# Two edits to a one-core transformer kernel: where 8.9 MB of zeros are written from, and a ring of four decay slots cut to two

## The chip, the cores and the metric

One core of a Trainium2 chip runs the whole kernel in one launch. The metric is device time in microseconds (us). The engines are TensorE (PE, with its weight loads as PEld), VectorE (DVE), ScalarE (ACT), GpSimd (POOL) and SyncE (SP), which here only issues DMAs. Each engine runs its own instructions strictly in the order in which they were written; semaphores order the engines among each other.

## The reference

A first block (gated delta rule, causal attention, gated FFN) is followed by a second one of two layers on latent and context tokens; its odd layer uses the HGRN2 scan, and both layers end in a mixture of experts. What the change touches is this part of the scan, for 8 heads and 2 directions, in chunks of 64 tokens:

```python
g_end = gcum[:, :, -1]
k_end = kc * jnp.exp(g_end[:, :, None] - gcum)
chunk_states = jnp.einsum("bcshk,bcshv->bchkv", k_end, vc)
s_final, s_in = lax.scan(_carry_step, s0, (jnp.moveaxis(jnp.exp(g_end)[..., None], 1, 0),
                                           jnp.moveaxis(chunk_states, 1, 0)))
...
o_intra = jnp.einsum("bchls,bcshv->bclhv", att, vc)
o_inter = jnp.einsum("bclhk,bchkv->bclhv", qc * jnp.exp(gcum), s_in)
```

The experts compute, per token, `(silu(t @ wg) * (t @ wu)) @ wd` for two chosen experts. The kernel scatters the tokens to a DRAM table, `token_rows`, of 34 * 64 = 2176 rows of 1024 floats (8.9 MB), so that each expert finds its tokens in neighbouring rows. Rows that no token is sent to must hold zeros, so the table is zeroed once, ahead of the first scatter.

## The kernel before, in words

Everything is float32. The kernel is a sequence of stages. Each is a block of five programs, one for each engine, with its own semaphores; at its end all engines meet in a barrier, POOL clears the stage's semaphores one by one, and a second barrier lets the next stage begin (lines 162 to 168). No engine passes the end of a stage before every engine has finished its program of it, SP included.

Weights stream through a ring of six slots of 1 MB (`Feed`, line 171). SP loads a unit into a slot once TensorE's matmuls on the slot's last unit are done (`Feed.run`, line 208), and at the end of a stage it issues the first six units of the next plan (`run_ahead`, line 238). All these loads go through SP's one DMA queue, q1, at line 191. In most plans a unit has rows of 1 KB in DRAM (128 x 8 x 256 floats).

**The zeros.** `gated_hidden` (line 1399), the FFN's up-projections of the first block, has a POOL program: a memset of 4 KB per partition in the unused `o_b`, then 17 DMAs of 512 KB from there to `token_rows`, and a wait until all have landed (lines 1411 to 1416). They go through POOL's queue, q0. The mixture of experts waits for `rows_zeroed` at line 2527, in the second block.

**The scalars' stage.** `gdn_scalars` (line 1107) is an earlier, short stage between the attention and the two groups of the delta rule. Its SP program is `feed.run` alone: four loads of its own plan and six of the next one, each waiting for matmuls of the modulation (line 1101). The next stage, `turn` (line 295), starts with 16 transposes at line 307.

**The scan.** `hgrn2` (line 2752) is one stage. It runs over U = 16 steps n (head n // 2, direction n % 2) in a software pipeline. In step n:

- TensorE projects one tile (n even) or two (n odd) for step n + 4 (`beside(n)`, line 2793; line 3015), computes the chunk states of step n (lines 3049 and 3052), transposes and scores for step n + 1, and for even n the outputs of a head (lines 3062 to 3067). The projected tiles alternate between two PSUM banks, so a tile starts only when the tile before the last was copied out (`room`, line 2988).
- VectorE masks, makes the gates, products and sums of later steps, and last the running states of step n (`states(n)`, lines 2885 and 2888).
- ScalarE copies the turned keys (`copy_turned(n)`, lines 2950 and 2954), computes the five exponentials of step n + 2 (`exps(n + 2)`, lines 2936 to 2943), and only then copies TensorE's projected tiles out of PSUM (`evacuate`, lines 2919, 2921 and 2926), each behind a table load where the function changes. For odd n a head's output follows (line 2958).

The fifth exponential, line 2943, is that of `ge`, the decay of each chunk: 128 x 4 values in a ring of four slots, filled by VectorE at line 2847 and read by `states(n)` at line 2888. Before it overwrites a slot, ScalarE waits at line 2942 until `states(n - 4)` is done.

Of the kernel before, what the change touches and what calls it, by code (L numbers as in the profile page):

```python
# [23 lines left out]
ACT = mybir.ActivationFunctionType  # L24
AX = mybir.AxisListType

P = 128
D = 1024
DC = D // P
SEQ = 256  # L30
# [6 lines left out]
WIDE = 256  # L37
# [6 lines left out]
MOST_ROWS = (ITEMS + 2) * CAP  # L44
# [1062 lines left out]
def gdn_scalars(kit, u, w_ba, bias, alog, mem):  # L1107


    nc = kit.nc  # L1110
    new = lambda name: mem.enter_context(kit.sb(name, [P, 2, HEADS]))
    raw, beta, g, gc, egc, kbe, kdec = [new(n) for n in ("ba_a", "beta", "g", "g_sum", "g_exp", "beta_exp", "k_decay")]
    b0 = kit.bank[0][:, 0:32].rearrange("p (t n) -> p t n", t=2)
    sums = kit.bank[1][:, 0:16].rearrange("p (t n) -> p t n", t=2)
    totals = kit.bank[1][:, 16:24]
    cond, staged, chunks = kit.cond, kit.staged, MOD_CHUNKS[0]
    e, one, ln = [mem.enter_context(kit.sb(n, [P, 2, HEADS])) for n in ("sp_e", "sp_u", "sp_w")]
    with stage(nc, "cond_zeroed", "cond_ready", "used", "drained", "ba_ready", "beta_ready", "raw_ready", "abs_ready", "e_ready", "one_plus", "log_ready",
               "g_ready", "sums_ready", "copied", "exp_ready", "v") as (
            block, cond_zeroed, cond_ready, used, drained, ba_ready, beta_ready, raw_ready, abs_ready, e_ready, one_plus, log_ready, g_ready, sums_ready,  # L1120
            copied, exp_ready, vsem):
        @block.sync
        def _(sp):
            kit.feed.run(sp, used, [j + 1 for j in range(2 * len(chunks))])

        @block.tensor
        def _(pe):
            kit.wait_small(pe)
            for t in range(2):
                for k in range(DC):  # L1130
                    last = pe.matmul(b0[:, t, :], u[:, k, t * P:(t + 1) * P], w_ba[:, k, :], start=k == 0, stop=k == DC - 1)
            last.then_inc(ba_ready, 1)
            pe.wait_ge(cond_ready, 2)
            for b in chunks:
                if b == chunks[-1]:
                    pe.wait_ge(g_ready, 1)
                    pe.matmul(totals, kit.c("ones"), g[:, 0, :], start=True, stop=True)
                    pe.matmul(sums[:, 0, :], kit.c("tri_f"), g[:, 0, :], start=True, stop=True)
                    pe.matmul(sums[:, 1, :], kit.c("tri_f"), g[:, 1, :], start=True, stop=True).then_inc(sums_ready, 1)
                modulation_chunk(kit, pe, used, b, kit.bank[4 + b // 4])  # L1140

        @block.scalar
        def _(act):
            act.wait_ge(cond_zeroed, 1)
            act.activation(cond[:, :, 0], kit.cols("c_ctx_2", 0, 8), ACT.Silu).then_inc(cond_ready, 1)
# [12 lines left out]
            act.activation(kdec[:, 0, :], kdec[:, 0, :], ACT.Exp).then_inc(exp_ready, 1)  # L1158
            act.wait_ge(used, 8)
            act.copy(staged[:, 0, :], kit.bank[4][:, :]).then_inc(drained, 1)  # L1160
            act.wait_ge(used, 10)
            act.copy(staged[:, 1, 0:P], kit.bank[5][:, 0:P]).then_inc(drained, 1)

        @block.vector
        def _(dve):
            v = Signal(vsem)
            dve.memset(cond[:, :, :], 0.0).then_inc(cond_zeroed, 1)
            kit.wait_small(dve)
            dve.wait_ge(beta_ready, 1)
            dve.tensor_tensor(raw[:, :, :], b0[:, :, 8:16], bias[:, :].unsqueeze(1).broadcast_to([P, 2, 8]), ALU.add).then_inc(raw_ready, 1)  # L1170
            dve.wait_ge(e_ready, 1)
            dve.tensor_scalar(one[:, :, :], e[:, :, :], 1.0, None, ALU.add).then_inc(one_plus, 1)
            dve.wait_ge(log_ready, 1)
            v.link(dve, dve.tensor_scalar(one[:, :, :], one[:, :, :], 1.0, None, ALU.subtract))
            v.link(dve, dve.tensor_tensor(e[:, :, :], e[:, :, :], one[:, :, :], ALU.subtract))
            v.link(dve, dve.tensor_tensor(e[:, :, :], e[:, :, :], ln[:, :, :], ALU.add))
            v.link(dve, dve.scalar_tensor_tensor(raw[:, :, :], raw[:, :, :], 0.0, e[:, :, :], ALU.max, ALU.add))
            dve.wait_ge(e_ready, 2)
            dve.scalar_tensor_tensor(g[:, :, :], raw[:, :, :], -1.0, alog[:, :].unsqueeze(1).broadcast_to([P, 2, 8]),
                                     ALU.mult, ALU.mult).then_inc(g_ready, 1)  # L1180
            dve.wait_ge(sums_ready, 1)
            v.link(dve, dve.tensor_copy(gc[:, :, :], sums))
            dve.tensor_tensor(kdec[:, 0, :], totals, gc[:, 0, :], ALU.subtract).then_inc(copied, 1)
            dve.wait_ge(exp_ready, 1)
            v.by(dve.tensor_tensor(kbe[:, :, :], beta[:, :, :], egc[:, :, :], ALU.mult))
    return beta, g, gc, kbe, kdec
# [209 lines left out]
                dve.tensor_copy(out[:, h0 + 2:h0 + 4, :], kit.bank[5][:, :].rearrange("p (a b) -> p a b", a=2)).then_inc(v_copied, 1)  # L1396


def gated_hidden(kit, x, T, widths, hidden, zero):

    nc = kit.nc
    feed = kit.feed
# [3 lines left out]
        done += [m, m]  # L1406
    with ExitStack() as mem:
        sg = mem.enter_context(kit.sb("silu_gate", [P, 2, T]))
        with stage(nc, "pair_ready", "silu_ready", "hidden_ready", "zeroed") as (block, pair_ready, silu_ready, hidden_ready, zeroed):
            @block.gpsimd  # L1410
            def _(pool):
                pool.memset(zero, 0.0).then_inc(zeroed, 1)
                pool.wait_ge(zeroed, 1)
                for r in range(MOST_ROWS // P):
                    pool.dma_start(kit.token_rows[r * P:(r + 1) * P, :], zero).then_inc(kit.rows_zeroed, 16)
                pool.wait_ge(kit.rows_zeroed, 16 * (MOST_ROWS // P))

            @block.sync
            def _(sp):
                feed.run(sp, pair_ready, done)  # L1420
# [123 lines left out]
def first_block(kit, inp, h, mem0, zg, rest, rest_turned):  # L1544

    nc = kit.nc
    pair = lambda ap: ap.rearrange("p a b -> p (a b)")
    with ExitStack() as mem:
        new = lambda name, tiles: mem.enter_context(kit.sb(name, [P, tiles, SEQ]))
# [3 lines left out]
        ob = new("o_b", DC)  # L1553
# [32 lines left out]
        rmsnorm(kit, h, [(slice(0, SEQ), lambda c: u[:, c, :], lambda c: kit.col("ln_pre_ffn", c), None, None)])  # L1586
        with ExitStack() as m2:
            hidden = m2.enter_context(kit.sb("ffn_hidden", [P, FF_TILES, SEQ]))
            gated_hidden(kit, ux, SEQ, [WIDE] * 11, hidden, ob[:, 0:4, :].rearrange("p c t -> p (c t)"))
            project_down(kit, lambda k: hidden[:, k, :], SEQ, [2] * 11, lambda e, s, m, ps: e.tensor_copy(ya[:, m, :], ps))  # L1590
        rmsnorm(kit, ya, [(slice(0, SEQ), lambda c: h[:, c, :], lambda c: kit.col("ln_post_ffn", c), None, lambda c: h[:, c, :])])
        with ExitStack() as m2:
# [1159 lines left out]
def hgrn2(kit, x2, hn, out):  # L2752
# [11 lines left out]
    with ExitStack() as mem:  # L2764
# [8 lines left out]
        ex = new("exps", 2, 3, SEQ)  # L2773
        rel = ex[:, :, 0, :]
        end = new("end_less_sum", 2, T2)
        ge = new("chunk_decay", 4, 2, NCH)
        qk = new("q_k_rel", 4, 3, SEQ)
        kend = new("k_end", 2, T2)
        kt = new("k_end_tokens", 2, 6, P)
# [3 lines left out]
        with stage(nc, "tile_ready", "evacuated", "shifted", "lower_exp", "f_ready", "log_ready", "rel_ready", "exp_ready",  # L2783
# [22 lines left out]
            def _(dve):  # L2806
# [22 lines left out]
                def sums(n):  # L2829
# [14 lines left out]
                    at = lambda j: g[:, :, j:j + 1].broadcast_to([P, NCH, C])  # L2844
                    v.by(dve.tensor_tensor(chunks(rel[:, n % 2, :]), g, at(mid[d]), ALU.subtract))
                    v.by(dve.tensor_tensor(chunks(end[:, n % 2, LAT]), at(last_of[d]), g, ALU.subtract))
                    v.by(dve.tensor_copy(ge[:, n % 4, 0, :], g[:, :, last_of[d]]))
                    j = (SEQ - 1, 0)[d]
                    v.by(dve.tensor_scalar(end[:, n % 2, CTX], s[:, CTX], -1.0, s[:, j:j + 1], ALU.mult, ALU.add))
                    v.wait(dve)  # L2850
# [28 lines left out]
                def states(n):  # L2879
# [5 lines left out]
                    v.link(dve, dve.tensor_copy(st[:, n % 4, order[d][0], :], b[:, 0:P]))  # L2885
                    for i in range(NCH - 1):
                        a, z = order[d][i], order[d][i + 1]
                        v.link(dve, dve.scalar_tensor_tensor(st[:, n % 4, z, :], st[:, n % 4, a, :], ge[:, n % 4, 1, a:a + 1],
                                                             b[:, (i + 1) * P:(i + 2) * P], ALU.mult, ALU.add))
                    dve.nop().then_inc(states_ready, 1)  # L2890

# [17 lines left out]
            def _(act):  # L2909
# [22 lines left out]
                def exps(n):  # L2932
# [5 lines left out]
                    act.activation(rel[:, n % 2, :], rel[:, n % 2, :], ACT.Exp).then_inc(exp_ready, 1)  # L2938
                    act.activation(ex[:, n % 2, 2, :], lf[:, n % 4, LAT], ACT.Exp).then_inc(exp_ready, 1)
                    act.activation(end[:, n % 2, :], end[:, n % 2, :], ACT.Exp).then_inc(exp_ready, 1)  # L2940
                    if n >= 4:
                        act.wait_ge(states_ready, n - 3)
                    act.activation(ge[:, n % 4, 1, :], ge[:, n % 4, 0, :], ACT.Exp).then_inc(exp_ready, 1)

                def copy_turned(n):
                    act.wait_ge(kt_ready, n + 1)
# [291 lines left out]
```

## Time and profile before

| what | value |
|---|---|
| median of three runs | 2735.8 us (2735.51 to 2736.76) |
| the profiled execution | 2735.51 us, its span 2733.3 us |
| PE busy | 2423.1 us, 89% of the span |
| DVE, ACT, POOL busy | 1122.8, 530.7 and 58.0 us |
| granted TensorE clock, mean | 0.928 of full speed |
| DMA | 487.21 MB, mean 178 GB/s |
| `token_rows<-o_b` | 17 DMAs of 512 KB, issued from 643.6 to 652.3 us |
| `hgrn2`, first matmul to last copy | 2063.0 to 2342.2 us |

The busy shares are means over many stages; whether an edit costs anything is read in its own stage, from the instruction that TensorE waits for there. In the rows below a time in square brackets is the idle time of the engine just before the instruction, with what ended it; "SPq" and "PEq" are the sequencers of SP and PE, and the duration of an SPq DMA row is the time that the issue took SP, not the time to landing. PEclk is the granted clock of TensorE: 1.00 is 2.4 GHz and 0.50 is 1.2 GHz.

### The profile page before, as it was taken

The page shows a single profiled execution, that of the slowest core. Times are in us where ns is not written, and L with a number is a line of the kernel's source. Part 1 is how long each engine was busy: PE and PEld are TensorE (multiplying, and loading weights), DVE is VectorE, ACT ScalarE, POOL GpSimd, SP SyncE. Part 2 cuts the span into 40 slices and gives each one's busy share as a digit, 9 for nine tenths or more (in the row PEclk, how much of TensorE's full clock was granted, in tenths as well). Part 3 has the DMA queues.
Part 4 walks back from the last instruction along what each step waited for, and adds up shares of the span by engine and source line. Part 5 has one row for each costly group of instructions (what it writes and reads, how often), then busy time and mean ns, then how long its engine had stood idle before and what let it go on. Part 6 is the DMA issues. An engine that isn't in the chain of part 4 may idle for free. (4 is left out here: it accounts for less than half of the span.)

```text
span 2733.3 us, 35582 instructions
## 1 busy us (share of the span) xinstructions
PE 2423.1 (89%) x14207; PEld 1646.0 (60%) x14207; DVE 1122.8 (41%) x2411; ACT 530.7 (19%) x1032; POOL 58.0 (2%) x62
## 2 busy tenths in 40 slices
PE   7998977797998689999877969999978999879996
PEld 6887877786887534454864444444437567645543
DVE  1465133312001259984565134445541455224222
ACT  0123411101000110013320021111112666121111
POOL 0000022001000000000000000000000000000000
PEclk9999989998999789999788979999988999979997
DMA  7443452145441412555003239997962222469995
GB/s 240 139 138 95 149 205 94 48 152 209 154 154 62 158 33 91 185 185 185 1 1 115 75 127 379 374 387 275 382 253 77 70 85 78 173 251 382 386 386 200
DMA packets 310300, 487.21 MB, mean 178 GB/s; under 512 B 12882, under 2 KB 192132, under 8 KB 310020
## 3 DMA queue, kind: packets, MB, share of 16 engines
q1 hardware_dynamic: 294368, 458.21, 47.1%
q10 hardware_dynamic: 11604, 11.68, 1.5%
q0 software_dynamic: 4176, 15.21, 1.4%
q8 instruction: 106, 1.74, 0.3%
q14 instruction: 46, 0.38, 0.0%
HBM read 468.80 MB, written 16.25 MB: 177 GB/s over the span
## 5 line engine op out<-in xcount | busy, mean ns | idle before, releaser
L1788 PE MATMUL bank<-hn,weights 128*128 128x512 f32 x640 | 280.0, 598 | 8.6 <-PEq L164 8.6
L1788 PEld LDWEIGHTS bank<-hn,weights 128*128 128x128 f32 x640 | 121.7, 191 | 159.6 <-issue 159.6
L1861 DVE SCALAR_TENSOR_TENSOR conv_sum<-mixer_then_weights_ahead,vec,conv_sum 128x572 f32<-128x572 f32 x240 | 174.9, 813 | 0.0
L2598 PE MATMUL bank<-hn,expert_out 64*128 64x512 f32 (+1 forms) x656 | 159.5, 564 | 15.2 <-DVE x_both L3136 8.2
L482 PE MATMUL bank<-u,weights 128*128 128x256 f32 x768 | 171.2, 380 | 1.4 <-PEq L164 1.4
L3015 PE MATMUL bank<-hn,weights 128*128 128x512 f32 (+1 forms) x512 | 169.2, 488 | 0.0
L3135 DVE SCALAR_TENSOR_TENSOR x_both<-bank,mod,x_both 128x256 f32<-128x256 f32 x184 | 88.3, 480 | 195.3 <-PE bank L2598 195.1
L2587 PE MATMUL bank<-weights,gathered 128*64 128x256 f32 x1344 | 161.4, 384 | 5.7 <-DMA weights<-in_moe_w_up 3.4
L482 PEld LDWEIGHTS bank<-u,weights 128*128 128x128 f32 x768 | 145.3, 191 | 25.2 <-issue 6.5
L1433 PE MATMUL bank<-u,weights 128*128 128x256 f32 x704 | 154.3, 383 | 4.9 <-PEq L164 4.9
L1433 PEld LDWEIGHTS bank<-u,weights 128*128 128x128 f32 x704 | 135.2, 192 | 23.8 <-issue 5.1
L2587 PEld LDWEIGHTS bank<-weights,gathered 128*64 128x64 f32 x1344 | 91.2, 137 | 89.6 <-issue 42.5
L3015 PEld LDWEIGHTS bank<-hn,weights 128*128 128x128 f32 x512 | 96.0, 190 | 65.3 <-issue 58.4
L3165 DVE SCALAR_TENSOR_TENSOR x_both<-bank,mod_later,x_both 128x256 f32<-128x256 f32 x144 | 63.1, 479 | 167.7 <-PE bank L2598 165.4
L2235 PE MATMUL bank<-mixer_then_weights_ahead,weights 128*128 128x512 f32 x256 | 111.3, 595 | 0.0
L2598 PEld LDWEIGHTS bank<-hn,expert_out 64*128 64x128 f32 x656 | 50.8, 190 | 82.9 <-issue 40.7
L534 PE MATMUL bank<-u,weights 128*128 128x256 f32 x384 | 85.3, 386 | 4.8 <-DVEq L542 4.8
L3136 DVE SCALAR_TENSOR_TENSOR x_both<-bank,mod,x_both 128x256 f32<-128x256 f32 x184 | 87.4, 475 | 0.0
L2235 PEld LDWEIGHTS bank<-mixer_then_weights_ahead,weights 128*128 128x128 f32 x256 | 48.6, 191 | 60.1 <-issue 60.1
L534 PEld LDWEIGHTS bank<-u,weights 128*128 128x128 f32 x384 | 74.4, 194 | 15.5 <-DVEq L542 5.0
L2587 PE MATMUL bank<-weights_ahead,gathered 128*64 128x256 f32 x640 | 77.4, 384 | 2.9 <-DMA weights_ahead<-in_moe_w_up 1.4
L573 PE MATMUL bank<-ffn_hidden,weights 128*128 128x256 f32 x352 | 77.9, 385 | 2.2 <-PEq L164 2.2
(513 smaller groups left out, 3363.7 us busy)
## 6 DMA issues: line engine op xcount, KB each, us to landing
weights<-in_mod_w SPq DMA_DIRECT2D x48, 1024.0 KB, 7.3
weights<-in_moe_w_gate SPq DMA_DIRECT2D x42, 1024.0 KB, 9.6
weights<-in_moe_w_up SPq DMA_DIRECT2D x42, 1024.0 KB, 10.5
weights<-in_moe_w_down SPq DMA_DIRECT2D x42, 1024.0 KB, 10.2
weights<-in_w_in SPq DMA_DIRECT2D x36, 1024.0 KB, 5.0
weights<-in_ab_w_in SPq DMA_DIRECT2D x20, 1024.0 KB, 5.2
mixer_then_weights_ahead<-in_moe_w_gate SPq DMA_DIRECT2D x20, 1024.0 KB, 9.5
mixer_then_weights_ahead<-in_moe_w_up SPq DMA_DIRECT2D x20, 1024.0 KB, 10.6
```

The source lines that it names most:

```text
L482: last = pe.matmul(bank(n), unit[:, k, m * P:(m + 1) * P], x(k), start=k == 0, stop=k == ktiles - 1)
L534: last = pe.matmul(kit.bank[n % 4][:, 0:T], unit[:, k, m * P:(m + 1) * P], x(k), start=k == 0, stop=k == DC - 1)
L573: last = pe.matmul(kit.bank[m][:, 0:T], unit[:, k, m * P:(m + 1) * P], x(at + k), start=at + k == 0, stop=at + k == total - 1)
L1433: last = pe.matmul(kit.bank[which + n % 2][:, 0:T], unit[:, k, m * P:(m + 1) * P], x(k), start=k == 0, stop=k == DC - 1)
L1788: last = pe.matmul(tile_bank(n)[:, :], unit[:, k, lane * P:(lane + 1) * P], hn[:, k, :], start=k == 0, stop=k == DC - 1)
L1861: ins = dve.scalar_tensor_tensor(s, x, w, s, ALU.mult, ALU.add)
L2235: last = pe.matmul(kit.bank[n % 4][:, 0:T2], unit[:, k, (n % 2) * P:(n % 2 + 1) * P], x(k), start=k == 0, stop=k == DC - 1)
L2587: last = pe.matmul(bank[lane(ab), 0:256], xg[:, k, j // 2, :], unit[:, k, ab * 256:(ab + 1) * 256], start=j < 2 and k == 0, stop=j >= 2 an ...
L2598: last = pe.matmul(kit.bank[6 + ab][:, 0:T], y[lane(ab), m * P:(m + 1) * P], spread[lane(ab), :], start=True, stop=True)
L3015: last = pe.matmul(bank, units[key][:, k, lane * P:(lane + 1) * P], hn[:, k, cols], start=k == 0, stop=k == DC - 1)
L3135: e.scalar_tensor_tensor(x2[:, c, CTX], ps[:, CTX], m(5, c, 0), x2[:, c, CTX], ALU.mult, ALU.add)
L3136: return e.scalar_tensor_tensor(x2[:, c, LAT], ps[:, LAT], m(5, c, 1), x2[:, c, LAT], ALU.mult, ALU.add)
```

## The change

There are two independent edits.

1. The zeros are written from `gdn_scalars`. POOL's memset goes there, into a new tile `zero_rows`; SP issues the 17 DMAs, behind its ten weight loads and in the same stage. `gated_hidden` has no POOL program any more. Nothing waits for the zeros before line 2527.
2. The ring of `ge` has two slots. ScalarE's wait ahead of the fifth exponential of step n is now for `states(n - 2)`, from n = 2 on.

```diff
+    zero = mem.enter_context(kit.sb("zero_rows", [P, D]))
...
+        @block.gpsimd
+        def _(pool):
+            pool.memset(zero[:, :], 0.0).then_inc(zeroed, 1)
+
         @block.sync
         def _(sp):
             kit.feed.run(sp, used, [j + 1 for j in range(2 * len(chunks))])
+            sp.wait_ge(zeroed, 1)
+            for r in range(MOST_ROWS // P):
+                sp.dma_start(kit.token_rows[r * P:(r + 1) * P, :], zero[:, :]).then_inc(kit.rows_zeroed, 16)
...
-            @block.gpsimd
-            def _(pool):
-                pool.memset(zero, 0.0).then_inc(zeroed, 1)
-                pool.wait_ge(zeroed, 1)
-                for r in range(MOST_ROWS // P):
-                    pool.dma_start(kit.token_rows[r * P:(r + 1) * P, :], zero).then_inc(kit.rows_zeroed, 16)
-                pool.wait_ge(kit.rows_zeroed, 16 * (MOST_ROWS // P))
-
...
-        ge = new("chunk_decay", 4, 2, NCH)
+        ge = new("chunk_decay", 2, 2, NCH)
...
-                    v.by(dve.tensor_copy(ge[:, n % 4, 0, :], g[:, :, last_of[d]]))
+                    v.by(dve.tensor_copy(ge[:, n % 2, 0, :], g[:, :, last_of[d]]))
...
-                    if n >= 4:
-                        act.wait_ge(states_ready, n - 3)
-                    act.activation(ge[:, n % 4, 1, :], ge[:, n % 4, 0, :], ACT.Exp).then_inc(exp_ready, 1)
+                    if n >= 2:
+                        act.wait_ge(states_ready, n - 1)
+                    act.activation(ge[:, n % 2, 1, :], ge[:, n % 2, 0, :], ACT.Exp).then_inc(exp_ready, 1)
```

SP's instructions from the attention's stage to the first group of the delta rule, with the kernel before as - and the changed one as + (in this part of the file its line numbers are up to 8 higher; each branch at L162 is a stage's end):

```order
 L191 DMA weights<-in_mod_w 128x8x256 x6
 L162 UNCONDITIONAL_BRANCH
-L1122 UNCONDITIONAL_BRANCH
+L1127 UNCONDITIONAL_BRANCH
 L191 DMA weights<-in_mod_w 128x8x256 x10
-L162 UNCONDITIONAL_BRANCH
-L1269 UNCONDITIONAL_BRANCH
+L1132 DMA token_rows<-zero_rows 128x1024 x17
+L162 UNCONDITIONAL_BRANCH
+L1277 UNCONDITIONAL_BRANCH
 L191 DMA weights<-in_mod_w 128x8x256 x8
```

The 17 writes stand between the last weight load of the stage and its end, and ahead of every later load in SP's queue.

ScalarE in the scan, from the last exponentials of an odd step to the tile that its next step copies out; the order is the same in both kernels, and L2943 is the instruction (L2943 in both) whose wait is now for a later state:

```order
L2940 ACTIVATE end_less_sum<-end_less_sum 128x512
L2943 ACTIVATE chunk_decay<-chunk_decay 128x4
L2926 ACT_TABLE_LOAD
L2926 ACTIVATE forget<-bank 128x512
L2921 ACT_TABLE_LOAD
L2921 ACTIVATE q_and_gate<-bank 128x256
L2958 COPY hgrn_out<-bank 128x256
L2930 ACT_TABLE_LOAD
L2930 ACTIVATE log_forget<-forget 128x512 x2
L2950 COPY k_end_tokens<-bank 128x256
```

Nothing moved; but both copies out of PSUM (L2926 and L2921) stand behind the instruction that waits.

## Rows read from the trace of the kernel before

**Rows 1.** Page, part 1: engine, busy us, share of the span, instructions.
```profile
PE 2423.1 (89%) x14207; PEld 1646.0 (60%) x14207; DVE 1122.8 (41%) x2411; ACT 530.7 (19%) x1032; POOL 58.0 (2%) x62
```
**Rows 2.** Window of the scan: us, busy time by engine, PEclk, DMA share, GB/s.
```profile
2240.00:2260.00 20.00, 20.00 (x121) 13.33 (x120) 10.43 (x29) 14.01 (x26) 0.00 (x0) 1.00 0.32 105
```
**Rows 3.** Timeline, end of gdn_scalars and start of turn: start, duration, instruction, idle before.
```profile
346.99 3.64 PE L1101 MATMUL bank<-weights,cond 128*32 128x128 f32 x64 [1.46 <-DMA weights<-in_mod_w]
350.65 4.13 SPq L191 DMA_DIRECT2D weights<-in_mod_w  x2
356.59 3.34 PE L307 MATMUL bank<-const,qkv_b 128*128 128x128 f32 x16 [5.96 <-PEq L164]
```
**Rows 4.** SP's ten issues from 330 to 356 us: ns min/median/max, first and last start.
```profile
L191 SPq DMA_DIRECT2D weights<-in_mod_w x10: 368/2562/2720, 332.5 to 352.2; - x10
```
**Rows 5.** Window behind SP's last issue of that stage.
```profile
354.80:362.00 7.20, 4.03 (x22) 3.85 (x23) 1.38 (x2) 1.17 (x2) 0.00 (x0) 0.68 1.00 354
```
**Rows 6.** SP's timeline, expert weights, rows of 2 and 4 KB, queue full.
```profile
2387.00 2.57 SPq L191 DMA_DIRECT2D weights<-in_moe_w_up  x1
2389.62 2.99 SPq L191 DMA_DIRECT2D weights<-in_moe_w_down  x2
```
**Rows 7.** Window behind it.
```profile
2392.60:2405.00 12.40, 3.90 (x72) 3.48 (x72) 5.68 (x17) 5.16 (x13) 0.00 (x0) 0.55 0.93 371
```
**Rows 8.** SP's timeline: its next loads, two stages on.
```profile
376.85 5.04 SPq L191 DMA_DIRECT2D weights<-in_mod_w  x4
```
**Rows 9.** The FFN's stage: matmuls, their waits, and a window while the zeros are written.
```profile
L1433 PE MATMUL bank<-u,weights x28: 379/379/767, 642.0 to 650.0; 128*128 128x256 f32 x28
  PEq L164: 4.9, 1
660.00:670.00 10.00, 10.00 (x48) 8.81 (x47) 0.42 (x1) 0.38 (x1) 0.00 (x0) 1.00 1.03 385
```
**Rows 10.** Timeline of the scan, ScalarE and VectorE in step 7 (line 2943 for step 9).
```profile
2243.02 0.19 ACT L2943 ACTIVATE chunk_decay<-chunk_decay 128x4 f32<-128x4 f32 x1
2243.23 1.28 ACT L2926 ACT_TABLE_LOAD   x1
2244.52 0.60 ACT L2926 ACTIVATE forget<-bank 128x512 f32<-128x512 f32 x1
2248.48 1.11 DVE L2888 SCALAR_TENSOR_TENSOR states<-states,chunk_decay,bank 128x128 f32<-128x128 f32 x3
```
**Rows 11.** Timeline of the scan, TensorE, steps 7 and 8.
```profile
2236.40 10.54 PE L3015 MATMUL bank<-hn,weights 128*128 128x512 f32 x32
2246.78 0.61 PE L3049 MATMUL bank<-v_tokens,k_end_tokens 128*128 128x128 f32 x4
2248.78 7.13 PE L3015 MATMUL bank<-hn,weights 128*128 128x512 f32 x16
```
**Rows 12.** Timeline of the scan, step 13.
```profile
2317.34 1.12 DVE L2888 SCALAR_TENSOR_TENSOR states<-states,chunk_decay,bank 128x128 f32<-128x128 f32 x3
2317.64 7.17 PE L3015 MATMUL bank<-hn,weights 128*128 128x256 f32 x32
```
**Rows 13.** TensorE behind idle times elsewhere: timeline, then windows.
```profile
798.42 0.89 PE L573 MATMUL bank<-ffn_hidden,weights 128*128 128x256 f32 x3 [2.18 <-PEq L164]
1711.94 2.08 PE L2598 MATMUL bank<-hn,expert_out 64*128 64x512 f32 x4 [2.94 <-DVE x_both L3136]
436.59 1.94 PE L307 MATMUL bank<-const,qkv_b 128*128 128x128 f32 x16 [1.78 <-PEq L164]
800.00:803.00 3.00, 3.00 (x8) 2.38 (x8) 0.00 (x0) 0.00 (x0) 0.00 (x0) 0.50 0.99 396
1712.00:1718.00 6.00, 6.00 (x22) 2.60 (x24) 2.57 (x8) 0.33 (x1) 0.00 (x0) 0.50 1.01 392
434.80:441.00 6.20, 3.04 (x27) 2.85 (x27) 2.08 (x3) 1.76 (x3) 0.00 (x0) 1.00 0.01 1
```

More of the change, by code:

```diff
@@ L1116, in gdn_scalars @@
     cond, staged, chunks = kit.cond, kit.staged, MOD_CHUNKS[0]
+    zero = mem.enter_context(kit.sb("zero_rows", [P, D]))
     e, one, ln = [mem.enter_context(kit.sb(n, [P, 2, HEADS])) for n in ("sp_e", "sp_u", "sp_w")]
     with stage(nc, "cond_zeroed", "cond_ready", "used", "drained", "ba_ready", "beta_ready", "raw_ready", "abs_ready", "e_ready", "one_plus", "log_ready",
-               "g_ready", "sums_ready", "copied", "exp_ready", "v") as (
+               "g_ready", "sums_ready", "copied", "exp_ready", "zeroed", "v") as (
             block, cond_zeroed, cond_ready, used, drained, ba_ready, beta_ready, raw_ready, abs_ready, e_ready, one_plus, log_ready, g_ready, sums_ready,
-            copied, exp_ready, vsem):
+            copied, exp_ready, zeroed, vsem):
+        @block.gpsimd
+        def _(pool):
+            pool.memset(zero[:, :], 0.0).then_inc(zeroed, 1)
         @block.sync
@@ L1396, in _, with gated_hidden @@
                 dve.tensor_copy(out[:, h0 + 2:h0 + 4, :], kit.bank[5][:, :].rearrange("p (a b) -> p a b", a=2)).then_inc(v_copied, 1)
-def gated_hidden(kit, x, T, widths, hidden, zero):
+def gated_hidden(kit, x, T, widths, hidden):
     nc = kit.nc
@@ L1408, in gated_hidden @@
         sg = mem.enter_context(kit.sb("silu_gate", [P, 2, T]))
-        with stage(nc, "pair_ready", "silu_ready", "hidden_ready", "zeroed") as (block, pair_ready, silu_ready, hidden_ready, zeroed):
-            @block.gpsimd
-            def _(pool):
-                pool.memset(zero, 0.0).then_inc(zeroed, 1)
-                pool.wait_ge(zeroed, 1)
-                for r in range(MOST_ROWS // P):
-                    pool.dma_start(kit.token_rows[r * P:(r + 1) * P, :], zero).then_inc(kit.rows_zeroed, 16)
-                pool.wait_ge(kit.rows_zeroed, 16 * (MOST_ROWS // P))
+        with stage(nc, "pair_ready", "silu_ready", "hidden_ready") as (block, pair_ready, silu_ready, hidden_ready):
             @block.sync
@@ L1588, in first_block @@
             hidden = m2.enter_context(kit.sb("ffn_hidden", [P, FF_TILES, SEQ]))
-            gated_hidden(kit, ux, SEQ, [WIDE] * 11, hidden, ob[:, 0:4, :].rearrange("p c t -> p (c t)"))
+            gated_hidden(kit, ux, SEQ, [WIDE] * 11, hidden)
             project_down(kit, lambda k: hidden[:, k, :], SEQ, [2] * 11, lambda e, s, m, ps: e.tensor_copy(ya[:, m, :], ps))
@@ L2887, in states @@
                         a, z = order[d][i], order[d][i + 1]
-                        v.link(dve, dve.scalar_tensor_tensor(st[:, n % 4, z, :], st[:, n % 4, a, :], ge[:, n % 4, 1, a:a + 1],
+                        v.link(dve, dve.scalar_tensor_tensor(st[:, n % 4, z, :], st[:, n % 4, a, :], ge[:, n % 2, 1, a:a + 1],
                                                              b[:, (i + 1) * P:(i + 2) * P], ALU.mult, ALU.add))
```

## The prediction

> **What bounds the kernel now.** I read the page's busy shares first: PE is busy 89% of the span, POOL 2% [rows 1]. So time is TensorE's, and an edit costs something only where TensorE then waits. Then I read each edit's own stage. In the scan TensorE is busy 20.00 of 20.00 us at full clock, DVE 10.43, ACT 14.01 [rows 2]: every microsecond that ScalarE holds up TensorE there is added to the total. In `gdn_scalars` it is the other way round: TensorE's last matmuls start at 346.99 and last 3.64, so they end at 350.63. SP is still issuing the last two weight loads until 350.65 + 4.13 = 354.78, and TensorE gets its next matmul at 356.59, after 5.96 us of idleness that ended in a barrier [rows 3]. SP is already the last engine at this stage's end. In the FFN's stage TensorE waited only 4.9 us, for the stage to begin; while the zeros are written it is busy 10.00 of 10.00 us [rows 9].
>
> **Edit 1, what it removes.** POOL's DMAs lie beside 150 us of matmuls that never wait. DMA is full there (share 1.03, 385 GB/s), but no matmul waits for it [rows 9]. POOL's wait for the landing is over long before the stage ends. Gain 0; bounds 0 and 4.9 us, the only idle time that the stage has.
>
> **Edit 1, what it adds.** Seventeen issues on SP behind 350.65 + 4.13 = 354.78, in a stage whose end waits for SP. What does one cost? An issue that finds room in the queue takes 0.37 us; with the queue full, one of 1 MB takes 2.56 us, the time in which the DMA engines move 1 MB [rows 4]. SP is held until there is room again. How much the queue holds shows in what is still moved after SP is let go. Behind 354.8 us, with rows of 1 KB, it is 7.2 us x 354 GB/s = 2.55 MB [rows 5]. Behind 2389.62 + 2.99 = 2392.61 us, with rows of 2 and 4 KB, it is 12.4 x 371 = 4.60 MB [rows 6, 7]. So it holds more bytes when rows are longer. The zeros have rows of 4 KB, and I take 4.6 MB.
>
> At 354.78 us 2.55 MB are queued; the zeros add 17 x 0.524 = 8.91 MB, together 11.46. SP is let go when 4.6 are left, after 6.86 MB at the 385 GB/s of [rows 9]: 17.8 us. The barrier, and TensorE's next matmul, come 17.8 us later. Lower bound: the queue has room for all of it, 17 x 0.42 us (0.37 and a gap) = 7.1 us. Upper bound: it holds 2.55 MB as in [rows 5], so 8.91 / 0.385 = 23.1 us. TensorE's clock is already half in the stretch of the idleness, and behind it (0.68 in the mean of 354.8 to 362) [rows 5]; a longer idleness finds it no lower.
>
> What is queued behind the zeros? SP's next load comes at 376.85, 22 us after the barrier's opening [rows 8]; the 4.6 MB left need 12 us. Nothing waits for it. The memset runs on an idle POOL at the stage's start.
>
> The Trainium skill weighs in against this term: its page "DMA: Bandwidth & Descriptors", section "Issuing engines are not separate DMA queues", says that all issuing engines share the same 16 DMA engines and that the time a sequencer spends on issuing is "usually small relative to the DMA itself". By that the edit would cost about its lower bound. The trace disagrees where the queue is full: 2.56 us per issue of 1 MB [rows 4].
>
> **Edit 2, what it moves.** The order of instructions is unchanged; one wait is later. In step n ScalarE's fifth exponential now waits for `states(n)` of the same step, and VectorE makes those last, after TensorE's chunk states of step n. Behind the waiting instruction on ScalarE stand a table load and the copy of TensorE's first projected tile of step n. For the next-but-one tile TensorE needs that copy.
>
> Odd steps, by step 7: the exponential runs at 2243.02 and the copy ends at 2244.52 + 0.60 = 2245.12, 2.10 us behind it. TensorE takes the bank again at 2248.78, so there are 3.66 us to spare. `states(7)` end at 2248.48 + 1.11 = 2249.59 [rows 10, 11]. So the exponential goes from 2243.02 to 2249.59, the copy ends at 2251.69, and TensorE, ready at 2248.78, waits 2.91 us; with about 0.1 for two semaphores, 3.0. The chain starts from TensorE's own chunk states (2246.78), so it is the same in every round and isn't absorbed. Odd steps 1 to 11 have this form: 6 x 3.0 = 18.0. Step 13 copies a narrower tile: states end at 2318.46, TensorE was ready at 2317.64 [rows 12], 0.82 + 2.1 = 2.9. There is no exponential left in steps 14 and 15. Together 20.9 us.
>
> Even steps: the same delay moves the copy by under 1 us, since here VectorE's states follow the exponentials closely, and the tile that needs the bank is the second in the block of 2236.40 + 10.54, some 7 us on [rows 11]. 0.
>
> Bounds of this term: 0, if TensorE finds other work (rival B), and 7 x 3.3 = 23, with 0.4 in place of 0.1 for the semaphores.
>
> The page "ScalarE: Activation LUTs", section "What ACT_TABLE_LOAD costs", of the Trainium skill puts a switch of tables at 1.283 us plus 1.38 of drain. By it each wait would be 1.38 longer, 9.7 us in all. The trace disagrees: the load of 1.28 from 2243.23 is followed by the copy at 2244.52, with no drain between [rows 10].
>
> **The clock behind the new waits.** The scan runs at full clock now [rows 2]. Elsewhere, TensorE idle for 2.18 us and then busy was at half clock from 800 to 803; idle for 2.94, it was at half from 1712 to 1718; idle for 1.78, it stayed at full [rows 13]. At half clock a matmul takes 767 ns where it takes 379 [rows 9], so 3.4 us at half lose 1.7 us, and 6 us lose 3.0. Idle times of 3.0 us are above both that were punished. I take 1.7 for each of seven, 11.9 us; bounds 0 and 21.
>
> **The sum.** 17.8 + 20.9 + 11.9 = 50.6 us on a span of 2733.3: 2783.9. Outside the span lie 2735.51 - 2733.3 = 2.2, so 2786.1; the profiled execution is 0.3 under the median of 2735.8. I say 2786.
>
> **Rivals.**
> - A: SP isn't held by the zeros, since the queue has room for them, the rest as forecast: 7.1 + 20.9 + 11.9 = 39.9, so 2775.6. For it: rows of 4 KB are a quarter as many as those of 1 KB for the same bytes (2176 in all). Against it: the queue is full when they come. The rule of the Trainium skill's page "DMA: Bandwidth & Descriptors" above would make this the outcome.
> - B: the scan's wait is hidden, because TensorE gets on by another way than the copied bank; only edit 1 costs: 2753.6. Against it: the busy 20.00 of 20.00, and that the bank's copy is an in-order instruction behind the wait.
> - C: the clock stays full in the scan: 17.8 + 20.9, so 2774.5. For it: the tile in the round is long, TensorE stays 85% busy. Against it: [rows 13].
> - D, the other side: the zeros in the FFN cost more than they seem to (they delay the stage's beginning of 4.9 us, [rows 9]), and SP's 5.96 us of idleness and ScalarE's 3.66 us of slack swallow both waits: 2735.8 - 4.9 = 2731. It decides only if SP's 17 issues take under 2 us and the states of an odd step end before 2246.7. The trace has them at 2249.59 and SP's shortest issue at 0.37.
> - E: both terms and the clock at their upper bounds: 23.1 + 23 + 21 = 67, so 2803.
>
> **How the numbers follow.** Forecast 0.55, A 0.12, C 0.15, B 0.07, D 0.03, E and beyond 0.08. A and C lie inside the range; both at once give 7.1 + 20.9 = 28.0, so 2764, its lower end; upward I stop at 2800, between the forecast and E: 2764 to 2800. The measurement tells about 0.2%, 5.5 us, from no change. Faster 0.03 (D), the same 0.02 (B, with most of SP's part hidden too), slower 0.95.
>
> **What would show it.** In the profile after: 17 rows of SPq `token_rows<-zero_rows`, in the sum some 17 to 18 us long, most of them held for a microsecond or more; an idle time of about 24 us before the first transpose at line 307 instead of 5.96; nothing new in the FFN's stage, 22 us or so later than now. In the scan: ScalarE's line 2943 waits for VectorE's line 2888 in every step from 0 to 13, 6.6 us in odd steps and 1 in even ones; TensorE's line 3015 waits 7 times, 3.0 us each, released by ScalarE's copies (lines 2926 and 2919); stretches at half clock behind these. Wrong would be: SP's issues short (A), no wait of TensorE at line 3015 (B), PEclk 1.00 in the scan (C).

## The result and the profile after

| | before | after |
|---|---|---|
| median (four runs each, taken together) | 2735.66 us | 2780.38 us |
| lowest to highest | 2735.16 to 2736.76 | 2772.92 to 2782.45 |
| profiled execution, its span | 2735.51, 2733.3 | 2780.2, 2778.3 |
| PE busy | 2423.1 us | 2428.4 us |
| mean granted clock | 0.928 | 0.926 |

The ratio after to before is 1.0158 [1.0139, 1.0177]: 44.7 us slower, where 50.6 were forecast. Put side by side matmul by matmul, the two traces differ in these places: +17.0 us at the first transpose of `turn`, +27.6 in the scan, and small drifts of the clock elsewhere that partly cancel.

**The end of `gdn_scalars`.** SP's timeline of the changed kernel, from the attention's end to the loads of the next plan (start, duration, instruction):

```profile
320.63 34.80 SPq L191 DMA_DIRECT2D weights<-in_mod_w  x11
355.48 16.21 SPq L1132 DMA_DIRECT2D token_rows<-zero_rows  x17
393.74 25.65 SPq L191 DMA_DIRECT2D weights<-in_mod_w  x6
```

TensorE's timeline, the last matmuls of that stage and the first transposes of the next:

```profile
347.65 3.22 PE L1101 MATMUL bank<-weights,cond 128*32 128x128 f32 x64 [1.42 <-DMA weights<-in_mod_w]
373.58 1.73 PE L307 MATMUL bank<-const,qkv_b 128*128 128x128 f32 x7 [22.72 <-PEq L164]
```

These answer [rows 3]. The idle time ahead of line 307 was 5.96 us and is 22.72: SP's 16.21 us stand in it. SP is let go at 371.69, and the transposes start 1.89 us later; before, the same two times were 354.78 and 356.59, 1.81 apart. SP's next load comes at 393.74, 22 us after SP was let go, so nothing was queued behind the zeros that anyone missed. The 17 issues by themselves (ns min/median/max, first and last start; then their landing):

```profile
L1132 SPq DMA_DIRECT2D token_rows<-zero_rows x17: 433/465/3043, 355.5 to 368.7; - x17
DMA to landing us min/median/max: 7.4/12.6/16.3
```

The windows while SP is held and behind it (us, busy time by engine, PEclk, DMA share, GB/s):

```profile
355.40:371.70 16.30, 0.00 (x0) 0.00 (x0) 0.00 (x0) 0.00 (x0) 0.00 (x0) 0.50 1.06 408
371.70:385.00 13.30, 10.04 (x72) 9.60 (x72) 5.72 (x14) 2.14 (x4) 0.00 (x0) 0.78 0.90 367
```

No engine computes for 16.3 us, and the DMA engines are full. The second window answers [rows 5] and [rows 7]: 13.3 us x 367 GB/s = 4.9 MB were still to move when SP was let go.

**The scan.** The waits from 2170 to 2400 us (engine, instruction, what it waited for: us in total, times, longest):

```profile
ACT chunk_decay L2943 <- DVEq L2890: 58.7, 14, 6.6
...
PE bank L3015 <- ACT forget L2926: 18.0, 6, 3.0
```

(L2890 is the signal with which VectorE says that the states are done.) Before, line 2943 waited for nothing. The seventh wait of TensorE stands further down in the same view, `PE bank L3015 <- ACT q_and_gate L2919: 2.8, 1, 2.8`. One round in ScalarE's timeline, answering [rows 10]:

```profile
2246.92 0.20 ACT L2943 ACTIVATE chunk_decay<-chunk_decay 128x4 f32<-128x4 f32 x1 [6.56 <-DVEq L2890]
2247.14 1.28 ACT L2926 ACT_TABLE_LOAD   x1
2248.43 0.60 ACT L2926 ACTIVATE forget<-bank 128x512 f32<-128x512 f32 x1
```

and in TensorE's, answering [rows 11]:

```profile
2244.01 0.61 PE L3049 MATMUL bank<-v_tokens,k_end_tokens 128*128 128x128 f32 x4
...
2249.09 10.02 PE L3015 MATMUL bank<-hn,weights 128*128 128x512 f32 x16 [3.00 <-ACT forget L2926]
```

From the chunk states to the copied bank the round is one chain now: matmuls 2244.01, VectorE's states up to 2246.82, the exponential at 2246.92, the copy until 2249.03, the tile at 2249.09. The table load starts 0.02 us behind the exponential and is followed by the copy with 0.01 us between. The Trainium skill's page "ScalarE: Activation LUTs" (section "What ACT_TABLE_LOAD costs") adds a drain of 1.38 us to each switch of tables; by that a wait would have been 4.4 us, an estimate. The trace does not show that drain.

In that tile the clock is at half: it lasts 10.02 us where 16 matmuls of 128x512 took 7.13 in [rows 11]. But this does not follow each wait. Windows of the scan:

```profile
2200.00:2220.00 20.00, 18.93 (x121) 13.11 (x119) 7.73 (x21) 7.30 (x16) 0.00 (x0) 1.00 0.40 132
2220.00:2240.00 20.00, 18.06 (x85) 10.52 (x86) 12.12 (x30) 15.62 (x27) 0.00 (x0) 1.00 0.08 28
2240.00:2260.00 20.00, 17.00 (x74) 10.23 (x73) 7.28 (x18) 10.63 (x18) 0.00 (x0) 0.83 0.00 0
...
2300.00:2320.00 20.00, 17.00 (x116) 12.01 (x115) 9.41 (x25) 12.58 (x22) 0.00 (x0) 1.00 0.16 54
```

PEclk is 0.83 in one window and 1.00 in others that hold a wait of 3 us as well (17.00 of 20 busy). Over the scan the half clock cost 6.2 us behind three of the seven waits, where I had put 1.7 us behind each of seven.

### The profile page after: what moved, and what is told of

It is laid out like the page before. It is cut to its first block and busy times, and to the rows that moved or that the text cites. A ratio compares the mean times of both kernels' runs of the same rounds, so it can differ in the third digit from the quotient of the medians.

```text
span 2778.3 us, 35581 instructions
## 1 busy us (share of the span) xinstructions
PE 2428.4 (87%) x14207; PEld 1648.9 (59%) x14207; DVE 1123.1 (40%) x2411; ACT 531.9 (19%) x1032; POOL 48.9 (2%) x45
## 5 line engine op out<-in xcount | busy, mean ns | idle before, releaser
L3015 PE MATMUL bank<-hn,weights 128*128 128x512 f32 (+1 forms) x512 | 175.4, 501 | 20.8 <-ACT forget L2926 18.0
L1433 PE MATMUL bank<-u,weights 128*128 128x256 f32 x704 | 154.6, 383 | 4.9 <-PEq L164 4.9
L3015 PEld LDWEIGHTS bank<-hn,weights 128*128 128x128 f32 x512 | 98.3, 195 | 90.5 <-issue 62.2
L1433 PEld LDWEIGHTS bank<-u,weights 128*128 128x128 f32 x704 | 135.4, 193 | 23.9 <-issue 5.1
```

The lines of the kernel that those rows point to most:

```text
L1433: last = pe.matmul(kit.bank[which + n % 2][:, 0:T], unit[:, k, m * P:(m + 1) * P], x(k), start=k == 0, stop=k == DC - 1)
L3015: last = pe.matmul(bank, units[key][:, k, lane * P:(lane + 1) * P], hn[:, k, cols], start=k == 0, stop=k == DC - 1)
```

## The experiments

They ran in three groups, each group on a chip of its own, with the kernel before beside it: median 2732.04 us for the two edits alone, the writes from GpSimd and the three slots; 2734.69 for the late exponential, the writes in the FFN, the short rows and the filled wait; 2734.68 for the other three. Its single runs spread from 2730 to 2740 us there, so ratios are given with their intervals. The questions: is each edit's cost the one that I gave it; what holds SP; what brings the half clock behind the waits; and is there a cheaper place.

### The first edit alone

The changed kernel with four slots again.

```diff
-        ge = new("chunk_decay", 2, 2, NCH)
+        ge = new("chunk_decay", 4, 2, NCH)
...
-                    if n >= 2:
-                        act.wait_ge(states_ready, n - 1)
+                    if n >= 4:
+                        act.wait_ge(states_ready, n - 3)
```

> Edit 1 alone: the zeros are issued by SP in gdn_scalars, the ring of the chunk decay keeps its four slots. Theory (the two edits add up, each by TensorE's idle time in its own stage): the idle time before line 307 is 22.7 us as in the changed kernel instead of 6.0, so 16 to 17 us slower than before, about 2752; no idle time at line 3015 in the scan. Rival (the edits share a cost, the changed kernel's shift is made by the scan's wait and the queue hides part of SP's hold): 5 us or less.

Measured: 2750.16 us, 1.0069 [1.0055, 1.0083], +18 us. From its timeline:

```profile
351.75 16.20 SPq L1132 DMA_DIRECT2D token_rows<-zero_rows  x17
...
369.85 3.25 PE L307 MATMUL bank<-const,qkv_b 128*128 128x128 f32 x16 [24.14 <-PEq L164]
```

SP's hold is the same 16.2 us as with both edits, and the scan has no wait at line 3015. The idle time is 24.14 - 5.96 = 18.2 us longer than in [rows 3], but that isn't the cost: in this execution TensorE ran the matmuls ahead of it at a fuller clock, and was done with them 5 us earlier (345.7 against 350.6). The run with the writes in the FFN, below, leaves this stage as it was before and had the same clock here:

```profile
352.80 3.65 PE L307 MATMUL bank<-const,qkv_b 128*128 128x128 f32 x16 [8.03 <-PEq L164]
```

Against that the transposes start 369.85 - 352.80 = 17.05 us later, as in the changed kernel (17.0). The idle time ahead of a barrier depends on when TensorE came to it; the time at which the barrier opens is what the edit moves.

### The second edit alone

The kernel before with two slots and the later wait, as in the change.

> Edit 2 alone: the ring of two slots, zeros as before from POOL in the FFN. Theory: seven idle times of TensorE at line 3015, 3.0 us each, 20.8 us, and 3 to 6 us of half clock behind some of them: 24 to 27 us slower, 2760 to 2763. Rival (the half clock behind each wait costs 1.7 us without exception): 32.7 us, 2768. Rival (the half-clock stretches in the changed kernel belong to its shifted phase and not to the waits): 21 us, 2757.

Measured: 2763.53 us, 1.0114 [1.0098, 1.0129], +31 us, where I had expected 24 to 27. In the traces all but 1 us of it is within the scan: 20.8 of TensorE's idleness, the rest half clock. The waits of the scan:

```profile
ACT chunk_decay L2943 <- DVEq L2890: 60.1, 14, 6.6
...
PE bank L3015 <- ACT forget L2926: 18.0, 6, 3.0
```

The waits are those of the changed kernel. The half clock costs about 9 us here against 6.2 there: it follows four of the seven waits, the first two and the last two, where in the changed kernel it follows the first, the third and the fourth. So the idle part of this term is fixed by the program, and the clock part isn't. The two edits alone sum to about 49.6 us (18.1 + 31.5), 5 more than the 44.7 of both together.

### Both edits again

The changed kernel once more, with the kernel before beside it, but not on the chip of the two edits alone.

> The changed kernel once more, beside the others and on their chip. Theory (the two edits add up): 18 us of the zeros alone and 31 us of the ring alone, so 49 us, less what the clock gives back elsewhere: 44 to 50 us slower. Rival (they overlap): under 40.

Measured: 2777.71 us (2775.14 to 2781.9), 1.0161 [1.0147, 1.0175], +43 us, just under the 44 to 50 that I had expected. The trace again has 16.5 us more idle time at line 307, 20.8 in the scan and 6.1 of half clock there, this time behind the first three waits. Both together cost some 6 us less than the sum of the two alone, but each of the three intervals is about 4 us wide to either side, so the difference is not clear of the noise. In the traces the idle times add up, and 3 us of half clock in the scan are missing.

### The zeros early, from GpSimd

The first edit alone, but POOL issues the writes at the stage's start, on its own queue; SP issues loads only.

```diff
+            pool.wait_ge(zeroed, 1)
+            for r in range(MOST_ROWS // P):
+                pool.dma_start(kit.token_rows[r * P:(r + 1) * P, :], zero[:, :]).then_inc(kit.rows_zeroed, 16)
...
-            sp.wait_ge(zeroed, 1)
-            for r in range(MOST_ROWS // P):
-                sp.dma_start(kit.token_rows[r * P:(r + 1) * P, :], zero[:, :]).then_inc(kit.rows_zeroed, 16)
```

> Edit 1 with one difference: POOL issues the 17 writes, in the same stage gdn_scalars, through its own queue; ring of four. Theory (what costs is that SP is held behind a full queue): SP is not held by the zeros; but 8.9 MB now share the DMA engines with the weight loads that TensorE waits for (lines 1101, 6.1 us of idle time before), and these wait longer, at most until all the zeros are moved: 3 to 15 us slower. Rival (what costs is the moment at which the zeros are moved, no matter who issues them): 16 to 23 us slower. Rival (with SP free nothing is left): same as before within 1 us.

Measured: 2749.27 us, 1.0064 [1.005, 1.0078], +17 us, where I had expected 3 to 15: no better than SP's place. From its timeline:

```profile
322.81 9.14 POOL L1128 DMA_DIRECT2D token_rows<-zero_rows  x17 [0.32 <-POOL zero_rows L1125]
...
354.90 3.64 PE L1101 MATMUL bank<-weights,cond 128*32 128x128 f32 x64 [22.62 <-DMA weights<-in_mod_w]
...
370.14 3.65 PE L307 MATMUL bank<-const,qkv_b 128*128 128x128 f32 x16 [7.84 <-PEq L164]
```

SP's ten loads (ns min/median/max, first and last start), and the windows:

```profile
L191 SPq DMA_DIRECT2D weights<-in_mod_w x10: 368/2631/13690, 328.8 to 365.7; - x10
325.00:350.00 25.00, 7.28 (x196) 6.78 (x195) 1.38 (x7) 4.78 (x8) 6.96 (x14) 0.64 1.02 387
350.00:370.00 20.00, 6.54 (x134) 5.80 (x134) 0.52 (x3) 1.05 (x4) 0.00 (x0) 0.67 1.08 385
```

GpSimd isn't held: its 17 issues take 9.14 us. But SP isn't free either. One of its loads takes 13.69 us to issue, where the longest took 2.72 in [rows 4], and TensorE waits 22.62 us for a weight instead of 4.6. SP's last issue ends at 368.25, and the transposes start 1.89 us behind it, 17.3 us later than the 352.80 of the unchanged stage at the same clock. The DMA engines are full from 325 to 370 us. So the writes cost the same by either queue, and in both places SP is the last at the stage's end: once by its own writes, once by its loads, which come late behind the others' bytes. Not issuing the writes from SP doesn't help; not making them in this stage does.

### Three slots

The kernel before with `% 3` for `% 4` and, from n = 3 on, a wait for `states(n - 3)`.

> The ring of the chunk decay with three slots, the rest as before: the fifth exponential of step n + 2 waits for states(n - 1). Theory (only the wait for the same step's states costs): states(n - 1) are done 6 to 15 us ahead of it, no idle time of TensorE, 2735.7 within 1 us. Rival (a smaller ring costs by itself, by its placement in memory or by the extra wait in ScalarE's stream): 2 us or more slower.

Measured: 2733.68 us, 1.0007 [0.9998, 1.0016]. No wait of ScalarE at line 2943 and none of TensorE at 3015 is in the trace. Three slots cost nothing that is clear of the noise, two do: the cost is a step.

### Two slots, the exponential last in its step

The fifth exponential goes behind ScalarE's copies out of PSUM (`n < 2` keeps its place).

```diff
+                    if n < 2:
+                        decay(n)
+
+                def decay(n):
+                    if n >= 2:
+                        act.wait_ge(states_ready, n - 1)
+                    act.activation(ge[:, n % 2, 1, :], ge[:, n % 2, 0, :], ACT.Exp).then_inc(exp_ready, 1)
...
+                    if n + 2 < U:
+                        decay(n + 2)
```

> Ring of two slots with the wait for states(n) in step n, but ScalarE makes the fifth exponential of step n + 2 at the end of step n, behind its copies out of PSUM, in place of ahead of them; zeros as before. Theory (the wait costs only what is queued behind it, the copies of the projected tiles): no idle time of TensorE at line 3015, and the time of before within 2 us. Rival (the wait costs ScalarE's own time, wherever it stands, since ScalarE then starts the next step's logarithms late): 7 idle times of 1 to 3 us, 10 us or more slower.

Measured: 2733.08 us, 0.9993 [0.9984, 1.0002]: no difference, with two slots as in the change. The window is whole again:

```profile
2220.00:2240.00 20.00, 20.00 (x118) 12.46 (x117) 13.47 (x34) 13.45 (x25) 0.00 (x0) 1.00 0.16 53
```

It wasn't the shorter ring that cost time, but that the copies of TensorE's bank stood behind its wait.

### The zeros from SP, in the FFN

The kernel before, but in the FFN's stage SP issues the 17 writes, ahead of the stage's own loads, and waits for them at its end.

```diff
+                sp.wait_ge(zeroed, 1)
+                for r in range(MOST_ROWS // P):
+                    sp.dma_start(kit.token_rows[r * P:(r + 1) * P, :], zero).then_inc(kit.rows_zeroed, 16)
...
+                sp.wait_ge(kit.rows_zeroed, 16 * (MOST_ROWS // P))
```

> The zeros stay in the FFN's stage, but SP issues them, at the stage's start ahead of its own 16 loads; ring of four. Theory (SP held behind a full queue costs only where TensorE or a stage's end waits for SP): SP is held for some 10 us from 643 on, its next load is due at 658 and its data is used later still: same as before within 1.5 us. Rival (zeros ahead of weights in one queue cost anywhere): TensorE waits for weights in the FFN, 5 us or more slower.

Measured: 2739.21 us (2734.4 to 2741.95), 1.0017 [1.0008, 1.0026], +4.6 us. The profiled execution is the fastest of them, and its trace shows no new wait of TensorE: I can't say where the 4.6 us of the median are. What it shows is SP, in an empty queue:

```profile
642.68 18.81 SPq L1418 DMA_DIRECT2D token_rows<-o_b  x17
661.54 1.19 SPq L191 DMA_DIRECT2D weights<-in_w_ffn_gate  x1
...
643.00:661.00 18.00, 18.00 (x79) 15.61 (x78) 0.84 (x2) 0.77 (x2) 0.00 (x0) 0.93 1.00 405
```

(The last row is a window.) SP is held for 18.8 us here too, where I had expected some 10, but TensorE is busy 18.00 of 18.00: its weights had been loaded a stage ahead. And by 661 us 18 x 405 = 7.3 MB had moved, so about 1.6 of the 8.9 MB were left when SP was let go, not 4.6.

### The zeros with rows of 1 KB

The first edit alone, each 4 KB row written as four pieces of 1 KB.

```diff
-                sp.dma_start(kit.token_rows[r * P:(r + 1) * P, :], zero[:, :]).then_inc(kit.rows_zeroed, 16)
+                sp.dma_start(kit.token_rows[r * P:(r + 1) * P, :].rearrange("p (a b) -> p a b", a=4),
+                             zero[:, 0:D // 4].unsqueeze(1).broadcast_to([P, 4, D // 4])).then_inc(kit.rows_zeroed, 16)
```

> Edit 1 alone as in the run with the zeros alone, but each write has rows of 1 KB in place of 4 KB, with the same bytes. Theory (the queue holds a number of rows, so 4.9 MB of long rows but 2.6 MB of 1 KB rows): SP is let go when 2.6 MB are left, 6 to 7 us later than with 4 KB rows; idle time before line 307 about 30 us instead of 22.7 to 24.1, 24 to 26 us slower than before. Rival (the queue holds bytes, or a number of DMAs of which each counts the same): as with 4 KB rows, 17 to 19 us slower. Rival (only the DMA engines being busy matters): the same.

Measured: 2760.6 us, 1.0091 [1.0077, 1.0105], +26 us. From its timeline, and its windows:

```profile
356.34 25.82 SPq L1132 DMA_DIRECT2D token_rows<-zero_rows  x17
...
384.31 3.65 PE L307 MATMUL bank<-const,qkv_b 128*128 128x128 f32 x16 [32.16 <-PEq L164]
```

```profile
356.30:382.20 25.90, 0.00 (x0) 0.00 (x0) 0.00 (x0) 0.00 (x0) 0.00 (x0) 0.50 1.09 386
382.20:390.00 7.80, 4.31 (x22) 3.97 (x23) 1.38 (x2) 1.17 (x2) 0.00 (x0) 0.59 0.55 194
```

The same bytes in four times as many rows hold SP 9.6 us longer (25.82 against 16.20), and only 7.8 x 194 = 1.5 MB are left when it is let go. That in this place shorter rows hold SP longer, at the same bytes, is shown. A rule for what is left isn't: from [rows 5] I expected 2.6 MB, and the run before this one left about 1.6 MB with rows of 4 KB.

### The wait filled with matmuls

The second edit alone, with seven matmuls of 128x256 ahead of each waiting tile, into the bank from which the turned keys of the step before have been copied (line 2950); their result is used by nothing.

```diff
+                    if n >= 2 and n % 2 == 0:
+                        for _ in range(7):
+                            pe.matmul(kit.bank[(n - 1) % 2][:, 0:256], kit.c("ident"), kit.const[:, 0:256], start=True, stop=True)
```

> Edit 2 alone, and TensorE runs seven matmuls of 128 x 256 on constants, 2.7 us at full clock, ahead of the tile that would wait, in each of the seven places; their result is not used. Theory (the half clock follows from TensorE's idleness in the wait): idle times of 0.3 us are left, PEclk is 1.00 in the scan, and the 9 us of half clock of edit 2 alone are gone: 20 to 23 us slower than before. Rival (the half clock has another cause, the round's pattern of work): 30 us or more slower as edit 2 alone.

Measured: 2755.64 us, 1.007 [1.0056, 1.0084], +21 us, where the second edit alone cost 31. ScalarE still waits as long (`ACT chunk_decay L2943 <- DVEq L2890: 52.7, 14, 6.6`), and the clock is whole:

```profile
2200.00:2220.00 20.00, 20.00 (x123) 13.51 (x122) 11.69 (x30) 14.53 (x24) 0.00 (x0) 1.00 0.23 77
2240.00:2260.00 20.00, 20.00 (x128) 14.62 (x127) 9.20 (x24) 9.23 (x17) 0.00 (x0) 1.00 0.48 158
```

TensorE gained nothing by those matmuls but that it wasn't idle. So the 10 us are the clock's, and they follow from idleness in the wait. The 10 are a difference of two medians with about 4 us of interval each; in the traces the scan is 8.8 us shorter than with the second edit alone.

### Two of SP's loads left to a later stage

The kernel before, where `gdn_scalars` issues four units of the next plan ahead and leaves the last two to the stage that uses them.

```diff
+        for j in self.late:
+            self.load(sp, source(0, j))
+        self.late = []
...
-            for j in range(min(SLOTS, per)):
+            first = min(SLOTS, per)
+            self.late = list(range(first - leave, first))
+            for j in range(first - leave):
...
-            kit.feed.run(sp, used, [j + 1 for j in range(2 * len(chunks))])
+            kit.feed.run(sp, used, [j + 1 for j in range(2 * len(chunks))], leave=2)
```

> The kernel before, with the last two weight loads that SP issues in gdn_scalars (4.1 us on the held queue) left to SP's program two stages on, where their data is needed some 25 us later. Theory (in the kernel before, too, this stage ends when SP is let go): the idle time before line 307 falls from 6.0 to about 1.9 us, 4 us faster, ratio 0.9985. Rival (the idle time is the barriers' own, with POOL's clearing of 16 semaphores): no change.

Measured: 2730.23 us (2727.88 to 2732.56), 0.9984 [0.9975, 0.9993]. From its timeline:

```profile
352.87 3.65 PE L313 MATMUL bank<-const,qkv_b 128*128 128x128 f32 x16 [2.03 <-PEq L164]
```

The idle time falls from 5.96 to 2.03 us, and the kernel by 4.4. This is the mirror of the first edit: SP was the last at this barrier before the change, so taking issues away pays as adding them costs. It pays only until SP is no longer the last: its last issue now ends at 349.72, before TensorE's last matmul at 350.83. It is the fastest version found here, by 0.16%.

### Eight of the writes early

The kernel before, where SP issues 8 of the 17 writes in `gdn_scalars` and POOL the other 9 in the FFN.

```diff
+            for r in range(8):
+                sp.dma_start(kit.token_rows[r * P:(r + 1) * P, :], zero[:, :]).then_inc(kit.rows_zeroed, 16)
...
-                for r in range(MOST_ROWS // P):
+                for r in range(8, MOST_ROWS // P):
```

> Edit 1 alone, but SP issues only 8 of the 17 writes in gdn_scalars; the other 9 are made by POOL in the FFN as in the kernel before. Theory (SP is let go when the queue has room, and it had room for some 9 writes of 4 KB rows behind the loads): SP is held for 6.5 us, as for the first eight issues of the changed kernel, so 6 to 7 us slower. Rival (each write costs the stage the time in which it is moved, 1.25 us): 10 us. Rival (it costs only when all are there): within 2 us of before.

Measured: 2740.08 us, 1.0019 [1.001, 1.0028], +5.4 us. From its timeline:

```profile
351.00 6.54 SPq L1133 DMA_DIRECT2D token_rows<-zero_rows  x8
359.44 3.27 PE L308 MATMUL bank<-const,qkv_b 128*128 128x128 f32 x16 [14.48 <-PEq L164]
```

Half the writes hold SP 6.54 us, not half of 16.2: the first one waits for the weights ahead of it and the others find room, as the median of 0.465 us of all 17 has it. The idle time is 8.5 us longer than in [rows 3], but this execution had the fuller clock ahead of it too: against the 352.80 of the unchanged stage at that clock the transposes start 6.6 us later. I had expected 6 to 7; the median shows 5.4 (2.7 to 7.7).

## Why the prediction came out as it did

- **What bounds the kernel.** As told: SP at the end of `gdn_scalars`, TensorE in the scan. The barrier with SP last was confirmed from both sides (two loads fewer: -4.4 us; eight writes more: +5.4; seventeen: +18). Wherever SP is last, before and after, the transposes start 1.8 to 1.9 us behind the end of its last issue.
- **Gain from the removal in the FFN: 0.** The waits of the FFN are unchanged in the changed kernel (`PE bank L1433 <- PEq L164` still 4.9 us in all), and rival D fell with it.
- **SP's hold, forecast 17.8, measured 16.2.** SP is held and the stage with it, as told. Rival A (7.1 us) fell, and with it what the prediction drew from the Trainium skill's page "DMA: Bandwidth & Descriptors". But I had forecast most of the 17 issues to be held for a microsecond or more, and only six were: the first and the last took 3.04 and 2.94 us, four of the later ones 1.04 to 1.06, and ten took 0.43 to 0.47. What was off in the sum is the rate: I took 385 GB/s from a window in which loads and stores are mixed; while SP is held 408 are moved. 408 GB/s x 16.2 us = 6.6 MB, against my 6.86. The 4.6 MB left proved to be 4.9.
- **But "the queue holds 4.6 MB" isn't a property of the queue.** The same writes from an empty queue left about 1.6 MB, and with rows of 1 KB 1.5. That 4.6 came so near was in part luck: I took it from a stage with rows of 2 and 4 KB, and no run gives the rule. And SP's own writes are only one way to the cost: with GpSimd issuing them, the same 17 us came back as late weights and held loads. I had priced an issuing engine; what both ways share is full DMA engines in a stage that waits for its weights.
- **The scan's waits, forecast 7 of 3.0 us, 20.9; measured 20.8.** Places, count and length are as told: six of 3.0 and one of 2.8; line 2943 waits 14 times, 6.6 us at most. In even steps it waits 1.5 to 4.4 us where I had put 1, and as I had put it this costs TensorE nothing. Rival B fell.
- **The clock behind them, forecast 11.9, measured 6.2; the mis-sized term.** I read that idle times of 2.18 and 2.94 us had been followed by half clock, and took it for every wait. In the changed kernel three of seven were followed by it, for 1.5 to 2.9 us of loss each, and the other four, as long, by full clock. With the second edit alone it was four of seven and some 9 us. The filled wait shows the cause and the size of the whole, about 10 us; rival C (clock full) fell. Which of seven like waits is followed by half clock differs between runs with the same waits, and no run here settled what decides it.
- **The sum.** 50.6 forecast; the medians differ by 44.7 and the two traces by 45.0. At line 307 the trace has +17.0 against 17.8 (the hold is 1.6 shorter, and 0.8 came in elsewhere); in the scan +27.6 against 32.8, as the clock took 5.7 less. From line 307 to the scan's start the shift falls from 17.0 to 13.5 us with less than 1 us of change in idle time, so by half clock in other places; behind the scan it grows by 3.9, some 2.5 of it clock. I had left no term for these two, and that they nearly cancel is luck.

Still open: the 4.6 us of the zeros from SP in the FFN (expected within 1.5), what decides how much may be left to move when SP is let go, and whether both edits together really cost less than the two alone.

## What to carry to other kernels

Before a transfer is moved to another engine or stage, ask whether the DMA engines have free time there and who waits at the stage's end, not how long an issue takes: here 8.9 MB were free beside 150 us of matmuls and cost 17 to 18 us in a stage that waits for its weights and ends with SP, from either queue. Before a ring is made shorter, look at what stands behind the waiting instruction in its engine's order: the same two slots cost 31 us or nothing, by whether the exponential stood ahead of or behind the copies that TensorE waits for. And add to the idle time that a wait makes the half clock behind it, as a range: in the traces here 6 to 9 us on 20.8 us of idle time, 30% to 43%.

## What the runs showed of the hardware

- Stretches of writes to DRAM with rows of 4 KB moved 405 to 408 GB/s, more than the 385 of weight loads and writes mixed; the same bytes written in rows of 1 KB moved at 386.
- What was left to move when SP was let go varied from 1.5 MB (17 writes with rows of 1 KB) and about 1.6 (rows of 4 KB from an empty queue) to 4.9 MB (rows of 4 KB behind a full queue of 1 KB rows). Within one row of 17 issues, ten took 0.43 to 0.47 us, and the first and the last 3.04 and 2.94.
- GpSimd issued the same 17 writes in 9.14 us without being held, where SP took 16.2 and 18.8; but SP's loads behind them were then held, one for 13.69 us.
- Like waits of 3.0 us in TensorE were followed by half clock in three cases of seven (twice, not the same three) and in four of seven; with seven short matmuls in each wait, in none.
- Some microseconds of half clock came and went in stages that no edit touches: in the changed kernel 2.8 us fewer between 1600 us and the scan, with the same idle time.
